# Order of adds and norm products in the last block of an output projection on eight cores

**Trace summary.** The page is one execution under the profiler, slowest core; times in us unless marked ns, Lnnn a source line. Parts: engine busy times, 40 slices in busy tenths (PEclk is TensorE's granted clock), DMA queues, the critical chain, the costliest instruction groups (busy, mean ns, idle before and its releaser), DMA issues.

```text
span 1404.1 us, 21976 instructions; the slowest of 8 cores (1397.5 to 1404.1 us)
## 1 busy us (share of the span) xinstructions
PE 1288.6 (92%) x7738; PEld 681.2 (49%) x7738; DVE 560.6 (40%) x930; ACT 554.0 (39%) x1119; POOL 100.0 (7%) x132
## 2 busy tenths in 40 slices
PE   3779999999999999999989698899999999988994
PEld 2446665553454455345434243355655555533441
DVE  3444543035414522551355243332245454553135
ACT  5353522235506522550542232332146465663221
POOL 0010000000000000000001111100000000000001
PEclk9789999999999999999999899999999999999998
DMA  8686778642744554384438865746444444463756
GB/s 217 133 136 141 130 113 140 81 69 78 130 61 69 141 63 67 83 151 61 61 92 182 168 137 150 154 78 119 61 62 84 62 73 73 61 113 86 138 135 233
DMA packets 117009, 153.88 MB, mean 110 GB/s; under 512 B 5544, under 2 KB 91112, under 8 KB 114680
## 3 DMA queue, kind: packets, MB, share of 16 engines
q0 software_dynamic: 90256, 90.74, 42.4%
q1 hardware_dynamic: 25208, 61.09, 14.8%
q10 hardware_dynamic: 1440, 0.65, 0.2%
HBM read 197.78 MB, written 29.10 MB: 162 GB/s over the span
## 4 chain that ended last, share of the span: by engine, by line
PE 81%; DMA 6%; issue 5%; ACT 4%; DVE 3%; SPq 0%; ACTq 0%; DVEq 0%; POOL 0%; POOLq 0%
PE ps L341 27%; PE ps L641 15%; PE ps L494 9%; PE ps L600 5%; ACT arena L728 4%; PE ps L415 4%; PE ps L392 4%; DMA arena<-xw 2%; DMA h1s<-arena 2%; PE ps L676 2%; PE ps L346 2%; PE ps L427 2%; PE ps L342 2%; DVE arena L1040 1%; PE ps L606 1%
## 5 line engine op out<-in xcount | busy, mean ns | idle before, releaser
L341 PE MATMUL ps<-sb_wbuf,arena 128*128 128x512 bf16 (+1 forms) x1890 | 430.6, 380 | 4.9 <-DVE arena L1040 4.9
L1040 DVE TENSOR_TENSOR arena<-ps,arena 128x512 f32<-128x512 f32 (+7 forms) x320 | 189.5, 600 | 566.6 <-PE ps L495 161.3
L728 ACT ACTIVATE arena<-arena 128x512 bf16<-128x512 f32 (+9 forms) x363 | 264.7, 751 | 355.8 <-DVE arena L1040 278.2
L728 ACT ACTIVATE arena<-ps 128x512 bf16<-128x512 f32 (+9 forms) x319 | 172.0, 581 | 372.0 <-PE ps L342 135.7
L341 PEld LDWEIGHTS ps<-sb_wbuf,arena 128*128 128x128 bf16 (+1 forms) x1890 | 179.9, 98 | 228.5 <-issue 23.4
L641 PE MATMUL ps<-arena,sb_wbuf 128*128 128x384 bf16 (+1 forms) x1440 | 230.0, 313 | 0.0
L641 PEld LDWEIGHTS ps<-arena,sb_wbuf 128*128 128x128 bf16 x1440 | 138.4, 98 | 83.0 <-issue 12.0
L494 PE MATMUL ps<-arena,sb_wbuf 128*128 128x384 bf16 (+1 forms) x720 | 128.1, 330 | 0.0
L1040 DVE TENSOR_TENSOR arena<-ps,sb_gvec 128x512 bf16<-128x512 bf16 (+4 forms) x142 | 105.2, 777 | 55.6 <-PE ps L347 35.1
L600 PE MATMUL ps<-sb_wbuf,arena 128*128 128x512 bf16 (+1 forms) x480 | 116.7, 395 | 0.0
L346 PE MATMUL ps<-sb_ident,arena 128*128 128x128 bf16 (+1 forms) x520 | 49.3, 229 | 64.7 <-ACT arena L728 36.5
(11 more groups left out here) (110 smaller groups left out, 839.8 us busy)
## 6 DMA issues: line engine op xcount, KB each, us to landing
sb_wbuf<-w_in_a POOLq DMA_DIRECT2D x24, 1024.0 KB, 16.9
arena<-xw SPq DMA_DIRECT2D x16, 1024.0 KB, 8.3
sb_wbuf<-w_in_b POOLq DMA_DIRECT2D x16, 1024.0 KB, 14.1
sb_wbuf<-w_in_a POOLq DMA_DIRECT2D x24, 512.0 KB, 18.0
arena<-xw SPq DMA_DIRECT2D x36, 256.0 KB, 5.4
arena<-st_in SPq DMA_DIRECT2D x16, 512.0 KB, 9.2
ssamp<-arena SPq DMA_DIRECT2D x16, 512.0 KB, 2.8
sb_wbuf<-w_out_a POOLq DMA_DIRECT2D x8, 1024.0 KB, 18.7
```

The costliest lines, as they stand in the source:

```text
L341: e.matmul(psum[b][:T, 0:nco], lhsT=xTt[:, k, c0:c0 + T], rhs=wt[:, k, wc:wc + nco], start=k == 0, stop=False)
L728: return e.activation(out=out, in_=in_, func=func, **kw)
L1040: return e.tensor_tensor(out=out, in0=in0, in1=in1, op=op)
```

**Old kernel.**

- time, median of 3 runs: 1405.7 us (1402.91 to 1408.77)
- the profiled execution's own time: 1405.66 us
- its span on the slowest core: 1404.1 us (all cores 1397.5 to 1404.1)
- TensorE busy: 1288.6 us (92%)
- VectorE busy: 560.6 us (40%)
- ScalarE busy: 554.0 us (39%)
- 16 DMA engines, mean: 110 GB/s
- first and last store of y issued: 1361.1 and 1394.5 us

**Reference program.**

```python
def rmsnorm(x, g):
    x32 = x.astype(jnp.float32)
    y = x32 * lax.rsqrt(jnp.mean(x32 * x32, axis=-1, keepdims=True) + RMS_EPS)
    return (y * g.astype(jnp.float32)).astype(x.dtype)

def swa_layer(h, k, v, k_buf, v_buf, g_norm, w_in, sinks, w_out):
    ...
    o = o.astype(h.dtype) * jax.nn.silu(z)
    return h + o @ w_out

def trunk(...):
    ...
        h = swa_layer(h, k, v, k_buf, v_buf, g_norm_b[j], w_in_b[j], sinks[j], w_out_b[j])
    y = rmsnorm(h, g_final)
```

**Change tried.** In the last block VectorE's program takes the residual add of tile s + 1 ahead of the norm product of tile s. The square sums of blocks 0 to 2 are added once for all tiles, divided by 2,048 and given the epsilon; ScalarE's logarithm takes the sum of block 3 with that as its bias, so the reduction of each tile is gone. Blocks 1 to 3 use four PSUM banks (2 to 5) where they used two (0 and 1); block 0 keeps banks 0 and 1.

```diff
-        ss2 = sbt("ss2", [128, 10, 4], F32); ss3 = sbt("ss3", [128, 9, 4], F32)
+        ss2 = sbt("ss2", [128, 10, 4], F32); ss3 = sbt("ss3", [128, 9, 4], F32); ss3b = sbt("ss3b", [128, 9], F32)
...
-            nbank = {"proj": 0, "tr": 0}
+            nbank = {"proj": 0, "tr": 0, "ob": 0}
...
-                BANK[key] = b = {"proj": (0, 1), "tr": (2, 3)}[kind][nbank[kind] % 2]
+                BANK[key] = b = {"proj": (0, 1), "tr": (2, 3), "ob": (2, 3, 4, 5)}[kind][nbank[kind] % (4 if kind == "ob" else 2)]
...
-                b = pick("proj", "ob", blk, s)
+                b = pick("ob" if blk else "proj", "ob", blk, s)
...
                     SQ3(blk, s, T)
                     if blk == 3:
-                        e.wait_ge(*at("rs3r", s))
-                        act(rs3[:T, s:s + 1], rs3[:T, s:s + 1], AF.Ln, scale=1.0 / D, bias=EPS).then_inc(*done("rs3l", s))
+                        e.wait_ge(*at("ss3b"))
+                        e.wait_ge(*at("ss3", 3, s))
+                        act(rs3[:T, s:s + 1], ss3[:T, s, 3:4], AF.Ln, scale=1.0 / D, bias=ss3b[:T, s:s + 1]).then_inc(*done("rs3l", s))
...
-            for blk in range(1, 4):
+            def Y(s, T):
+                e.wait_ge(*at("rs3", s))
+                stt(h2[:T, :, s, :], h2[:T, :, s, :], rs3[:T, s:s + 1], gfin[:T, :].rearrange("p (a b) -> p a b", b=512),
+                    ALU.mult, ALU.mult).then_inc(*done("y", s))
+
+            for blk in range(1, 3):
                 for s, T in HS:
                     H2A(blk, s, T)
-                    if blk == 3:
-                        e.wait_ge(*at("ss3", 3, s))
-                        e.reduce_sum(out=rs3[:T, s:s + 1], in_=ss3[:T, s, :], axis=AX.X).then_inc(*done("rs3r", s))
-                        e.wait_ge(*at("rs3", s))
-                        if s == 0:
-                            e.wait_ge(*at("gfin"))
-                        stt(h2[:T, :, s, :], h2[:T, :, s, :], rs3[:T, s:s + 1], gfin[:T, :].rearrange("p (a b) -> p a b", b=512),
-                            ALU.mult, ALU.mult).then_inc(*done("y", s))
+            H2A(3, *HS[0])
+            e.wait_ge(*at("ss3", 2, 8))
+            e.reduce_sum(out=ss3b[:], in_=ss3[:, :, 0:3], axis=AX.X).then_inc(*done("ss3s"))
+            e.wait_ge(*at("ss3s"))
+            e.tensor_scalar(out=ss3b[:], in0=ss3b[:], scalar1=1.0 / D, scalar2=EPS, op0=ALU.mult, op1=ALU.add).then_inc(*done("ss3b"))
+            e.wait_ge(*at("gfin"))
+            for s, T in HS[1:]:
+                H2A(3, s, T)
+                Y(*HS[s - 1])
+            Y(*HS[8])
```

**Estimate beforehand.** VectorE's serial chain bounds the last block; with TensorE's 3.47 us pace VectorE ends near 1388.6 instead of 1398.65, 10 us earlier. With a tail of about 5.5 us and part of a microsecond or two of backlog: 1396.0 us, range 1392.5 to 1400.0.

**After the run.** The edit saved 0.64% of the run time.

| | before | after |
|---|---|---|
| time, median of 6 runs | 1408.55 us | 1398.4 us |
| ratio to before, 95% interval | 1 | 0.9936 (0.9917 to 0.9954) |
| the profiled execution's own time | 1405.66 us | 1396.99 us |
| its span on the slowest core | 1404.1 us (core 6) | 1395.4 us (core 0) |
| first matmul of the last block | 1351.74 us | 1352.24 us |

The change made the kernel faster by 0.64%; of 1405.7 us that is 9.0 us. By its interval the gain lies between 6.5 and 11.7 us.

What follows compares the result with a forecast made beforehand.

Steps and rivals of the forecast that it cites:

- The serial chain as the bound: Last projection block: add, square, reduction, logarithm and exponential, norm product run one after another, setting VectorE's 4.77 us per tile.
- TensorE as the new bound: Last block after the change: VectorE's work is some 3.1 us per tile, so TensorE's 3.47 us sets the pace.
- The four banks, said to keep TensorE from stopping: PSUM banks of the output projection: four keep TensorE from stopping, where it waited 1.16 us per tile; no separate gain given.
- The single sum of the first three blocks: Square sums of blocks 0 to 2 added once: saves little more, being off the path now; no size in us.
- 3.1 us of VectorE's work per tile: Last block: VectorE's work per tile taken as 0.68 plus 2.35 us, below TensorE's 3.47 us.
- The DMA backlog: Last block's stores and loads: about 378 GB/s wanted, so part of a microsecond or two of backlog expected.
- The feared loss of the whole gain: Last block: stores go no faster than one per 4.77 us, time stays at 1405; chance of within 0.5% was 0.18.

**Why the prediction was right, and where a step of it was not.**

**The main cause.** In the last block of the projection VectorE's program put a tile's norm product between two residual adds and had to wait for ScalarE's scale before each product. A tile therefore cost 4.77 us, while TensorE needed 3.45. With the next add ahead of the product, and the reduction of each tile gone, the wait runs beside other work, the period is TensorE's 3.45 us, and from the block's first matmul to the end of the last product (the stage) pass 36.73 us instead of 46.91. The order alone makes 6.8 of these 10.2 us; the square sums added once make the other 3.4 on top of it, and four banks for two nothing. The tail, from the last product to the span's end, gave back 1.0 us in the profiled executions, which leaves 9.2; the timed ratio of 0.9936 (0.9917 to 0.9954) makes 9.0 us of 1405.7.

**The serial chain as the bound: right.** The forecast took the 4.77 us for add, square, reduction, scale and product one after another. The order changed alone, with two banks and the reduction of each tile kept, brought the stage from 46.9 to 40.1 us; the square sums of the first three blocks added once, in the old order, brought it only to 45.6, since square, logarithm and exponential still lay between add and product.

**TensorE as the new bound: right.** Nine tiles at 3.47 us and two products behind them were to end 36.9 us after the block's start; it was 36.73, with VectorE waiting 0.50 us for TensorE on most tiles. The last scale was ready 2.23 us after its add began (forecast 2.5), while the product before it was still running.

**The four banks, said to keep TensorE from stopping: not needed.** With the two banks put back in the changed kernel TensorE still waited for nothing, and the stage was 36.74 us. In the old order four banks did let TensorE run on, 5.6 us ahead, but the stage stayed at 46.95 us. Once the add comes first, its bank is free 1 us after the matmuls end, with TensorE at the next tile for 3.45 us.

**The single sum of the first three blocks, said to save little more since it would be off the path: this step failed.** With the order alone, the stage was 40.1 us; with the sum as well, 36.7. The 3.4 us between them are a third of the stage's gain. The forecast looked at ScalarE's path to the scale, which is indeed hidden, but the reduction is an instruction of VectorE. Left where it stood, ahead of its product, it starts only when the next add is through, and the logarithm and the exponential that need it start after that. So 0.84 us from reduction to product came back into VectorE's own program on every tile, the period was 3.71 us instead of 3.45, and TensorE was not the bound. Order and sum gain 6.8 and 1.3 us each alone, but 10.2 together. The forecast's time did not suffer, because the change contains the sum and the forecast's 3.1 us of VectorE's work per tile (add and product) already left the reduction out: it used the sum's effect and put its worth at little. Whether the reduction moved behind the product would have done as well wasn't tried.

**The DMA backlog, put at a part of a microsecond or two: the size in words was right, the term in the sum too small, the reason right only in part.** The tail grew from about 5.5 us to 6.07 to 6.81, by 1.0 us in the profiled executions; the forecast's 1396.0 us, 9.7 less than before against 10.0 for the stage, has room for some 0.3. The forecast drew this from bandwidth: 378 GB/s wanted. The changed kernel's stretches from 1380 us on did run with the 16 DMA engines busy at a share of 0.99 to 1.02 and at 355 to 383 GB/s. The Trainium skill, "DMA: Bandwidth & Descriptors", section "Specifications", puts the limit of the memory for one core at about 358 GB/s. Two of these stretches (355 and 356) lie within 1% of it and one (383) 7% above; an earlier one at a share of 0.98 moved only 269 GB/s, so the trace doesn't show it as the limit here. With the stores of the first six tiles halved, and the share down to 0.61, the tail stayed at 6.14 to 6.20 us, and with those of the last two large tiles halved it fell to 5.50 to 5.84. So some 0.7 of the 0.6 to 1.3 us is the small last store coming 2.35 us behind a whole 1 MB store, because the last two products now follow each other directly. The feared loss of the whole gain, with one store per 4.77 us as the DMA's limit, did not come: stores went out every 3.45 us.

**The time.** Forecast were 1396.0 us from 1405.7, a gain of 9.7 us; measured were 9.0. In the profiles the stage gave 0.1 us more than forecast and the tail took 0.7 more. That 9.0 and the profiles' 9.2 lie so close is in part luck: the timed interval is 5 us wide, and the mean span of all cores fell by less than the last block says, from 1398.6 to 1391.5 us (7.1) with the two banks put back in the changed kernel, where stage and tail make 9.1, and by 4.5 with the order alone, where they make 6.8. Where these 2 us went is not shown.

**What to carry to other kernels.**

Where an engine that works in order waits for another engine's answer before a long operation, put the next piece's short operation, the one that frees a buffer upstream, ahead of it; and look for small instructions of the answering path that still stand in the same program, since one of 0.15 us kept 0.84 us per tile in it here. A wait for a buffer that shows on the upstream engine is worth more buffers only if the engine that frees them has time to spare: in the old order four banks for two took TensorE's wait away and left the stage as long as it was, and in the new one there was no wait to take away. When a stage gets shorter, the stores behind it come closer together, so look at the last two issues before calling the tail fixed.

**What the runs showed of the hardware that was not expected.**

A 256 KB store issued 2.35 us behind a 1 MB store from the same engine lands 3.5 to 4.2 us after its issue in the changed kernel and 3.6 to 4.6 us with the two banks put back; issued 3.17 us behind it (the order alone) or 4.83 us (before) it lands in 2.9 to 3.0 us, and 2.35 us behind a store of 512 KB in 2.9 to 3.2. With the earlier stores halved and the 16 engines at a share of only 0.61 to 0.70 in the 6 us ahead of it, the small store 2.35 us behind a whole 1 MB store still took 3.6 to 3.7 us. So the spacing and size of the last pair told more of the end than the load on the engines over the block: with the order alone the 1 MB stores took 6.8 to 9.3 us in the median to land, core by core, though the share had come down to 0.80 to 0.86 just ahead of the small store.
